# Routing by groups of four token tiles inside the output projection, lists by expert slot

**Trace summary.** One profiled execution on the slowest core, in us unless ns is written; L12 is line 12 of the kernel. 1 busy time (PEld: TensorE's weight loads), 2 busy tenths in 40 slices (PEclk: granted clock), 3 DMA queues, 4 the chain that ended last, 5 costly groups with the idle time before them and its releaser, 6 DMA issues. The chain is left out here.

```text
span 2244.3 us, 33038 instructions
## 1 busy us (share of the span) xinstructions
PE 2053.7 (92%) x10391; PEld 964.9 (43%) x10392; DVE 1253.8 (56%) x1146; ACT 817.7 (36%) x994; POOL 379.5 (17%) x335
## 2 busy tenths in 40 slices
PE   5999999989979999999998999629999999999992
PEld 1555454434423333333333555424544544445441
DVE  3874434400049889988997443473444444565650
ACT  2552323211135455555555121222333333443430
POOL 1000200000016423442242000031111111112110
PEclk8999999999989999999999999759999999999996
DMA  7322312141162444413430233326655655688746
GB/s 260 109 85 75 89 56 75 55 139 48 50 163 64 103 95 110 114 52 85 94 113 21 113 121 121 127 92 223 185 171 166 189 168 168 186 281 271 249 135 178
DMA packets 133527, 291.77 MB, mean 130 GB/s; under 512 B 10491, under 2 KB 43267, under 8 KB 133190
## 3 DMA queue, kind: packets, MB, share of 16 engines
q1 hardware_dynamic: 115008, 238.91, 33.0%
q0 software_dynamic: 12048, 43.26, 8.5%
q10 hardware_dynamic: 6390, 8.54, 1.0%
HBM read 226.98 MB, written 72.09 MB: 133 GB/s over the span
## 5 line engine op out<-in xcount | busy, mean ns | idle before, releaser
L1036 ACT ACTIVATE prob<-ring 128x1024 f32<-128x1024 f32 (+1 forms) x320 | 272.5, 894 | 199.1 <-PE ring L966 182.4
L1083 DVE TENSOR_TENSOR den<-den,prob 128x1024 f32<-128x1024 f32 (+3 forms) x256 | 325.9, 1273 | 33.9 <-ACT prob L1036 14.3
L980 PE MATMUL ops<-prob,v 128*64 128x512 f32 (+3 forms) x1280 | 273.0, 546 | 11.7 <-ACT prob L1036 8.4
L1679 ACT ACTIVATE act_g<-gps 128x512 f32<-128x512 f32 x40 | 23.9, 599 | 422.9 <-PE gps L1628 422.9
L1597 POOL DMA_INDIRECT s_sum<-ys,idx_to x39 | 62.6, 1604 | 532.6 <-DVE ys L1734 443.3
L980 PEld LDWEIGHTS ops<-prob,v 128*64 128x64 f32 x1280 | 77.4, 136 | 143.9 <-issue 87.9
L465 PE MATMUL acc<-w_hi,u_hi 128*128 128x512 f16 x512 | 123.7, 385 | 0.0
L962 PE MATMUL ring<-t_lo,t_hi 128*128 128x512 f16 (+3 forms) x320 | 112.9, 355 | 10.9 <-PEq L87 10.9
L465 PE MATMUL acc<-w_hi,u_lo 128*128 128x512 f16 x512 | 121.7, 381 | 0.0
L465 PE MATMUL acc<-w_lo,u_hi 128*128 128x512 f16 x512 | 121.0, 379 | 0.0
L921 POOL TENSOR_TENSOR ada_sum<-ada_rows,cond 128x512 f32<-128x512 f32 x8 | 8.5, 1057 | 663.1 <-DMA ada_rows<-in_ada_w_dram 390.5
(11 more groups left out here) (303 smaller groups left out, 3679.3 us busy)
## 6 DMA issues: line engine op xcount, KB each, us to landing
gate_stage<-in_moe_w_gate_dram SPq DMA_DIRECT2D x16, 2048.0 KB, 9.5
up_stage<-in_moe_w_up_dram SPq DMA_DIRECT2D x16, 2048.0 KB, 14.2
down_stage<-in_moe_w_down_dram SPq DMA_DIRECT2D x16, 2048.0 KB, 7.7
ada_rows<-in_ada_w_dram SPq DMA_DIRECT2D x64, 256.0 KB, 2.9
w_stage<-in_fox_w_in_dram SPq DMA_DIRECT2D x12, 1024.0 KB, 8.5
vt<-in_x_dram SPq DMA_DIRECT2D x16, 512.0 KB, 5.0
s_v<-vt ACTq DMA_DIRECT2D x32, 256.0 KB, 2.0
v<-s_v SPq DMA_DIRECT2D x8, 1024.0 KB, 12.1
```

The lines of the kernel that those rows point to most:

```text
L980: mm = nc.tensor.matmul(ops[c % 2][rows, w0:CH], v[sl][:, j, rows], prob[i % NPROB][:, a, w0:CH], start=(j == 0), stop=(i == last_of[c]), ...
L1036: nc.scalar.activation(prob[n % NPROB][:, :, w0:CH], ring[r % NRING][:, :, w0:CH], ACT.Exp).then_inc(exp_done, 1)
L1083: nc.vector.tensor_tensor(d, d, pr, ALU.add).then_inc(den_step, 1)
```

**Timings so far.**

| | us |
|---|---|
| median of 3 runs | 2243.24 |
| profiled execution: its own time | 2246.36 |
| its span | 2244.3 |
| PE busy | 2053.7 (92%) |
| DVE busy | 1253.8 (56%) |
| ACT busy | 817.7 (36%) |
| POOL busy | 379.5 (17%) |
| yps and ups and gps products, share of the chain that ended last | 9%, 8%, 9% |

**Task.**

```python
scores = sigmoid(xt @ router_w)                       # (2048, 16)
sel = (scores + router_b).reshape(T, 4, 4)            # 4 groups of 4 experts
grp = argmax(sum(top_k(sel, 2)[0], axis=-1))          # best group
_, local = top_k(sel of grp, 2)                       # two experts in it
w = scores at the two experts, divided by their sum
# tokens are sorted by expert, each expert's list padded to blocks of 128 rows
hid = silu(xb @ w_gate[e]) * (xb @ w_up[e])           # xb: 128 rows, w: 1024 x 512
y = hid @ w_down[e]                                   # 512 x 1024
out = x + gate1 * attention + gate2 * sum over the two experts of w * y
```

**Patch.** The stage `route` is gone. `merge` does its work in groups of four tiles: `select(g)` picks the experts of group g after tile 4g+5, `place(g)` makes the one-hot matrices after tile 4g+6, and TensorE adds `ranks(g)` and `info(g)` between two halves of later tiles' projections; the fourth group comes after the last tile. The lists are by expert and slot (16 x 16 columns) rather than by block, so that they need no block starts. The weights of the tokens are stored as 16 columns behind each row of `u2` and come with the gather. The first gather is issued in `merge`. Expert 0's gate and up weights are loaded and their high parts made in `merge`, over memory that attention's output has just left; their low parts are made by VectorE at the start of `experts`, where expert 0's down weights are now loaded. Loops of `merge` over tiles are unrolled.

```diff
-def merge(nc, x, router_w, K, dram):
+def merge(nc, x, router_w, router_b, source, K, dram):
...
+                def ranks(g):
+                    pe.wait_ge(s["picked"], FROM + g + 1)
+                    since(pe, s["hot"], g)
+                    nc.tensor.matmul(rank, earlier[:, :], both[:, :, :], start=False, stop=False, skip_group_check=True)
+                    for i in range(T - 1):
+                        after = both[:, i:i + 1, :].broadcast_to([P, T - 1 - i, E])
+                        nc.tensor.matmul(rank[:, i + 1:T], K["ones"][:, :], after, start=False, stop=False, skip_group_check=True)
+                    mm = nc.tensor.matmul(rank, K["ones"][:, :], over(taken[:, :], T), start=False, stop=True, skip_group_check=True)
...
+                def info(g):
+                    pe.wait_ge(s["hot"], FROM + g + 1)
+                    for i in range(2 * T):
+                        mm = nc.tensor.matmul(ips, at_place[:, i], of_slot[:, i].rearrange("p a b -> p (a b)"),
+                                              start=False, stop=(g == NG - 1 and i == 2 * T - 1), skip_group_check=True)
...
+                for t in range(TT - 1):
+                    project_half(t + 1, 0)
+                    if t:
+                        router(t - 1)
+                    if t >= 6 and t % 4 == 2:
+                        ranks((t - 6) // 4)
+                    if t >= 7 and t % 4 == 3:
+                        info((t - 7) // 4)
+                    project_half(t + 1, 1)
+                    turn(t)
+                router(TT - 2)
+                info(NG - 2)
+                turn(TT - 1)
+                router(TT - 1)
+                ranks(NG - 1)
+                info(NG - 1)
...
+                def select(g):
+                    dve.wait_ge(s["scored"], FROM + g + 1)
...
+                    then(tt(sel[:, :, :], sig[:, :, :], over(rb[:, :], T), ALU.add))
...
+                    for i in range(2):
+                        pk = pick[i][:, :, :]
+                        then(red(best[:, :], sel[:, :, :], AX.X, ALU.max))
+                        then(tt(pk, sel[:, :, :], spread(best[:, :], E), ALU.is_equal))
...
+                def place(g):
+                    dve.wait_ge(s["ranked"], FROM + g + 1)
...
+                    then(tt(at_place[:, :, :], spread(rows[:, :], P), over(places[:, :], 2 * T), ALU.is_equal))
...
+                    for i in range(2):
+                        chosen = pick[i][:, :, :].rearrange("p t (e a) -> p t e a", a=1).broadcast_to([P, T, E, E])
+                        local = at_local[:, i * T:(i + 1) * T].rearrange("p t (a l) -> p t a l", a=1).broadcast_to([P, T, E, E])
+                        then(tt(of_slot[:, i * T:(i + 1) * T], chosen, local, ALU.mult))
...
+                for t in range(TT):
...
+                    tt(ut[:, p], ut[:, p], mod2[:, 1], ALU.add).then_inc(s["u_ready"], 1)
+                    if t >= 5 and t % 4 == 1:
+                        select((t - 5) // 4)
+                    if t >= 6 and t % 4 == 2:
+                        place((t - 6) // 4)
+                select(NG - 1)
+                place(NG - 1)
...
-def route(nc, router_b, source, K, dram):
...
 def experts(nc, source, K, dram):
...
+                sp.dma_start(stage["down"], source["down"][0, 0].rearrange("(k p) n -> p k n", p=P)).then_inc(w_in["down"], 16)
+                for n in range(2):
+                    sp.wait_ge(s["first_low"], FROM + n + 1)
+                    sp.dma_start(stage[KINDS[n]], source[KINDS[n]][0, 1].rearrange("(k p) n -> p k n", p=P)).then_inc(w_in[KINDS[n]], 16)
...
                 take_x(0, 0)
+                take_weight(0, 0)
+                for n, kind in enumerate(KINDS[:2]):
+                    dve.wait_ge(K["first_hi"], FROM + n + 1)
+                    nc.vector.scalar_tensor_tensor(out=w_lo[kind][:, 0:KT, :], in0=stage[kind], scalar=WS, in1=w_hi[kind][:, 0:KT, :],
+                                                   op0=ALU.mult, op1=ALU.subtract).then_inc(s["first_low"], 1)
                 blocks(dve, body)
...
+            mm.start_counts()
+            merge(nc, x, router_w, router_b, source, K, dram)
+            experts(nc, source, K, dram)
```

More of the change, by code:

```diff
@@ L1115, in merge @@
         rstd = m.sb("rstd2", [P, TT])
+        TE = [P, T, E]
+        rb = m.sb("rb", [P, E])
+        earlier = m.sb("earlier", [P, P])
+        places = m.sb("places", [P, P])
+        rev_e = m.sb("rev_e", [P, E])
+        locals_ = m.sb("locals", [P, E])
+        token1 = m.sb("token1", [P, TT])
+        spare = m.sb("spare", [P, 1])
+        blk = m.sb("blk", [P, NBT])
+        sig = m.sb("sig", TE)
+        sel = m.sb("sel", TE)
+        lanes = m.sb("lanes", [P, 4, T * G])
+        gscore = m.sb("gscore", [P, T, G])
+        gwin = m.sb("gwin", [P, T, G])
+        best = m.sb("best", [P, T])
+        pick = [m.sb(f"pick{i}", TE) for i in range(2)]
+        both = m.sb("both", TE)
+        taken = m.sb("taken", [P, E])
+        group_sum = m.sb("group_sum", [P, E])
+        share = m.sb("share", [P, 2, T, E])
+        total = m.sb("total", [P, T])
+        tmp = m.sb("tmp", TE)
+        rows = m.sb("rows", [P, 2 * T])
+        rows_i = m.sb("rows_i", [P, 2 * T], I32)
+        part_i = m.sb("part_i", [P, 2 * T], I32)
+        at_place = m.sb("at_place", [P, 2 * T, P], F16)
+        at_local = m.sb("at_local", [P, 2 * T, E])
+        of_slot = m.sb("of_slot", [P, 2 * T, E, E], F16)
+        pad = m.sb("pad", [P, E * E])
+        cnt_i = m.sb("cnt_i", [P, E], I32)
+        nblk = m.sb("nblk", [P, E])
+        ends = m.sb("ends", [P, E])
+        first = m.sb("first", [P, E])
+        past = m.sb("past", [P, NBT, E], F16)
+        own = m.sb("own", [P, NBT])
+        own_first = m.sb("own_first", [P, NBT])
         yps = [m.ps(f"yps{i}", [P, D]) for i in range(2)]
@@ L1118, in merge @@
         rps = m.ps("rps", [P, 2, E])
+        tally = m.ps("tally_ps", [P, 512])
+        ips = tally[:, 0:E * E]
+        rank = tally[:, E * E:E * E + T * E].rearrange("p (t e) -> p t e", e=E)
+        cnt = tally[:, E * E + T * E:E * E + T * E + E]
         stage = [out_weights(K)[k // (PAIRS // 2)][:, k % (PAIRS // 2)] for k in range(PAIRS)]
-        rw_in = m.sem("rw_in")
+        rw_in, rb_in, spare_out, w_out = (m.sem(n) for n in ("rw_in", "rb_in", "spare_out", "w_out"))
         x_in = [m.sem(f"x_in{i}b") for i in range(2)]
@@ L1123, in merge, with spread, over @@
         u_out = [m.sem(f"u_out{i}") for i in range(2)]
-        names = "wo_hi_ready wo_lo_ready y_ready y_scaled h_ready square_done root_ready rstd_ready u_scaled u_ready u_turned uT_ready r_ready score_ready"
+        names = """wo_hi_ready wo_lo_ready y_ready y_scaled h_ready square_done root_ready u_ready u_turned uT_ready
+            r_ready score_ready scored iotas chain picked ranked hot info_done share_ready token_ready"""
         s = {n: m.sem(n + "2") for n in names.split()}
+        first_in = [K["w_in"][n] for n in KINDS]
+        def spread(ap, n):
+            return ap.rearrange("p (a b) -> p a b", b=1).broadcast_to([P, ap.shape[1], n])
+        def over(ap, n):
+            return ap.rearrange("p (b a) -> p b a", b=1).broadcast_to([P, n, ap.shape[1]])
         m.start_counts()
@@ L1131, in _, with load_x @@
             def _(sp):
[L1132 to L1142, removed]
+                def load_x(t):
+                    since(sp, s["h_ready"], t - 1)
+                    sp.dma_start(xt[:, t % 2], x[0, t * P:(t + 1) * P, :]).then_inc(x_in[t % 2], 16)
@@ new lines, in _ @@
+                for t in range(TT):
+                    sp.wait_ge(s["h_ready"], FROM + t + 1)
+                    sp.dma_start(dram["sum"][t * P:(t + 1) * P, :], ht[:, t % 2]).then_inc(h_out[t % 2], 16)
+                    if t + 2 < TT:
+                        load_x(t + 2)
+                    sp.wait_ge(s["u_ready"], FROM + t + 1)
+                    sp.dma_start(dram["u2"][t * P:(t + 1) * P, 0:D], ut[:, t % 2]).then_inc(u_out[t % 2], 16)
+                    if t in (2, 4):
+                        n = t // 2 - 1
+                        kind = KINDS[n]
+                        sp.wait_ge(s["wo_lo_ready"], FROM + PAIRS)
+                        sp.dma_start(K["stage"][kind], source[kind][0, 0].rearrange("(k p) n -> p k n", p=P)).then_inc(first_in[n], 16)
+                    if t >= 7 and t % 4 == 3:
+                        store_share((t - 7) // 4)
@@ L1143, in _, with count @@
+                store_share(NG - 1)
                 for p in range(2):
                     sp.wait_ge(h_out[p], FROM + 16 * (TT // 2))
-                    sp.wait_ge(u_out[p], FROM + 16 * (TT // 2))
+                    sp.wait_ge(first_in[p], FROM + 16)
+                sp.wait_ge(spare_out, FROM + 16)
+            @block.gpsimd
+            def _(pool):
+                def count(buf, pattern, base, channel=0):
+                    nc.gpsimd.iota(buf[:, :], pattern=pattern, base=base, channel_multiplier=channel,
```

(189 more changed lines are left out.)

285 lines of the change are left out of this document (117 added, 168 removed).

**After the run.** New time over old: 1.0064, so slower.

The changed kernel takes 2258.26 us (median of 4 runs, 2256.78 to 2259.77) against 2242.9 us before (4 runs, 2242.15 to 2245.63): ratio 1.0064, 95% interval 1.0049 to 1.0079. It is slower by 15 us, where 17 us less were forecast. The profiled execution has a span of 2255.1 us.

The account below looks back on a forecast made before the run. TensorE sets the pace up to the router, then 84.0 us are serial, nearly all VectorE routing and hand-overs. Saving 29, less 7, 1 and 4, nets 17 us: 2226 us, range 2213 to 2238.

Parts of the forecast that it names:

- Routing under the projection and a shorter tail save about 21 us net: Merge stage: tail of 55 us for 84 saves 29; 7 for TensorE and 1 for the start block go off.
- The third group's placing delays the last tile by 6 us: End of merge's tile loop: VectorE places the third group ahead of the last tile, costing 6 us.
- the terms of the sum: Tail: placing 6, residual to scores 13.8, select 7.5, ranks 2.5, placing 7.5, lists 2, tables 9, hand-over 6; 55 us.
- The extra start block costs 1 us: One additional start block takes 1 us off the saving.
- In the expert stage a wait for `h_lo` may grow by 4 us: VectorE also splits expert 0's weights, expert 1's loads start later; a 2.4 us wait may grow by 4.
- The strongest other side: VectorE's small operations delay most tiles about 2 us, unrolled loop fed slowly, expert start loses 10 us: 2247 us; no separate chance.

**Why the prediction was wrong.**

The main cause of the slower kernel is one wait in the expert loop: VectorE waits for its own last operation of a block (`ys`, which scales the expert's output) before it copies the next token weight. The table reads behind that wait then stand in front of `h_lo`, the low part of the hidden values, for which TensorE's down product waits. The same changed kernel with four weight slots, in which that wait looks three blocks back (and VectorE's loop is unrolled by four blocks), took 2223.7 us: 35 us less than the changed kernel's 2258.3 and 21 less than the 2244.5 of the kernel before, measured beside it. The kernel before with that wait, one table read and a one-column copy added, and nothing else, took 2277.1 us; without the wait, the read and the copy alone left it at 2244.0.

- *Routing under the projection and a shorter tail save about 21 us net.* Right in sum. From the first product of `merge` to the first of `experts` the time fell from 287.7 to 265.5 us, 22.2 less, and 1.0 us goes off for a later start of `merge`: 21.2. From the end of the projection to the first expert product it took 52.6 us (1434.8 to 1487.3). Forecast were 55, where the terms of the sum make 54.3. Most parts were close: from the residual to the router scores 13.8 us, selection 7.5, placing 7.1 for 7.5, list products 1.9 for 2, tables 9.4 for 9, hand-over to the first expert product 6.9 for 6. The rank products took 4.5 for 2.5.
- *The third group's placing delays the last tile by 6 us.* Too much: that tile's residual began at 1436.31 us, 1.5 us after TensorE turned from the projection to the next work (1434.8), since VectorE had nearly caught up by then. TensorE's full stage took more in return: first product to that point 213 us for 203.5, 9 us more where 7 were forecast. The added rank and list products are busy 7.8 us; the rest comes from the projection products, busy 190.4 us for 185.7, with a granted clock of 0.88 behind one group's rank products (both sums count overlapping rows, so they add up to more than 9).
- *The extra start block costs 1 us.* Right: TensorE's idle time ahead of `merge` was 10.17 us before and 11.16 after.
- *In the expert stage a wait for `h_lo` may grow by 4 us.* This is the step that failed. It looked only at the first expert (its wait went from 2.4 to 3.6 us) and put the rest of the stage at nothing: the new wait, the table read and the copy of 0.15 us at the end of VectorE's block have no term in it. The waits for `h_lo` came to 30.2 us in 13 places, and with the slower products behind some of them the stage took 37.9 us more, where at most 4 were allowed for.

The reasoning missed what the wait stops. In the kernel before, VectorE splits the next expert's weights in two operations of 4.4 us, then does `ys`, then `h_lo`, with no gap: its instruction stream reads the next block's table entries, about 0.6 us each, while the datapath is busy with the splits (at one expert start three reads lie between 1534.97 and 1536.79 us, beside a split from 1532.91 to 1537.33). With the wait, the stream stands until `ys` has ended, and four reads follow one another in front of `h_lo`: 0.87 us, the copy, 2.25 us. `h_lo` had 1.6 us of slack (it ended at 1609.99 us, TensorE took it up at 1611.62), so 3.3 us of gap make about 2 us of idle TensorE (1.9 to 2.9) in each of 12 more experts, 27.8 us more in all with the 1.2 us by which the first one grew. Behind six of the 13 waits the mean granted clock is 0.57 to 0.63 for 4 us, where in the kernel before the products had been slowed behind one; this adds 8.7 us to the busy time of the down products. Behind the other seven it stays at 1.00, and what decides it is open. The two together are 36.5 of the stage's 37.9 us. In blocks that begin no expert the same reads stand behind the wait and cost nothing, since VectorE waits there for ScalarE anyway (3.97 us in one of them).

The Trainium skill, "Advanced Engine Details and Errata", section "Sequencer Loop", says that the sequencer pushes engine instructions into a queue, where they wait for their semaphores, while others can be read and queued. The Trainium skill, "Perfetto Trace Analysis", section "Sequencer-only Instruction (DRAIN, etc)", draws the semaphore wait of such an instruction as time of the sequencer itself, which fetches the next instruction only when that one is done. By the two together, a wait written as an instruction of its own holds up everything behind it. The traces agree: between `ys` and `h_lo` the gap is 0.0 us in the kernel before, 3.3 us with the wait and four reads, and again 0.0 us with the reads and no such wait.

The strongest other side named was 2247 us, from VectorE's small operations holding up the tile loop, a slowly fed unrolled loop and a loss at the expert start. The kernel ended on that side, but for another reason: TensorE was busy 60 of 60 us in the tile loop, and the wait at the first expert grew by 1.2 us.

**What to carry to other kernels.**

In this kernel a wait of an engine for its own last operation cost more than the time to the end of that operation: the register reads and the arithmetic behind it lost their cover. Where it only guards a small buffer against reuse, give the buffer more slots and let the wait look some rounds back. When a diff adds a wait inside a loop, look in the profile of before for the places where that engine runs without a gap, and count the reads of registers that lie behind the new wait; an engine that is busy 56% of the time can be without slack at one point of each round.

**What the runs showed of the hardware that was not expected.**

- A read of one table entry into a register occupies VectorE's instruction stream for 0.62 to 0.7 us: 0.30 for the load, the rest arithmetic and a check. Four of them behind a wait made a gap of 3.1 us, while the same four, with no such wait ahead of them, made none (`ys` 1585.96 + 1.28, `h_lo` at 1587.22 us).
- A short wait of TensorE in a busy stretch can be followed by slower products, but need not be. In the changed kernel a wait of 1.91 us was followed by 4 us at a mean granted clock of 0.57, after a stretch at 1.00, while another of 1.91 us and one of 2.88 us were followed by 4 us at 1.00. The first six of the 13 waits were of the one kind, the other seven of the other. In the kernel before with the wait and one table read added, five of 13 slowed the products behind them; with the wait alone, where all but the first last only 1.1 to 1.6 us, just that first one of 2.5 us did. Over the stage it came to 8.7 us of slower products on 27.8 us of further waiting. What decides it is open.
